# A decoder layer on one core: other waits from the merge to the experts, and another order in the final stage

## The chip, the core and the metric

The kernel runs on one core of a Trainium2 chip. Five engines work side by side and meet at semaphores: PE (TensorE: matrix products and transposes), DVE (VectorE), ACT (ScalarE), POOL (GpSimd) and SP (SyncE, which here only issues transfers). PEld is PE's loading of weights. Transfers are started by SP, ACT or POOL and are carried out by 16 DMA engines. The metric is the device time of one execution in microseconds (us).

## The reference

One step of a decoder layer for 1024 prompt tokens and 64 sample tokens (8 sequences of 8), width 1024. Cut to what the change touches:

```
h   = LayerNorm(alpha * x + mix @ w_out)            # mix: RWKV-7 and retention groups
cl  = h @ router_coarse_w + b                       # 4 groups: the best one
fl  = h @ router_fine_w + b                         # 4 experts in it: the best two
ffn = sum over the two experts e: gate_e * (silu(h @ w1_e) * (h @ w3_e)) @ w2_e   # 16 experts, width 256
h   = LayerNorm(alpha * h + ffn)
ple = (p @ w_ple) * sigmoid(h @ w_ple_gate)         # p: 256 columns for each token
out = h + RMSNorm(ple)
```

Everything is float32. The kernel makes a float32 product from three float16 products (high x high, high x low, low x high).

## The kernel before, in words

Tokens stand in nine tiles of 128 rows (TILES = 9): eight of the prompt (NT = 8) and one with the 64 sample rows. The program is a row of stages; each is a block in which every engine has its own instruction stream, written out by hand, and all engines meet when a block ends. A `Signal` is a semaphore; `at(t, j)` is its value after the j-th increment in tile t. The stages are the input projection, the mixer, and then these four:

**Merge** (`merge`, L1709). For each tile PE multiplies the mixer's output with w_out (`mix`), DVE adds the residual and normalizes (`tile`, L1893; `normalize`, L1695; POOL computes the power -1/2 in the middle), PE transposes the result (`turn`, L1836), ACT evicts it (L1875), PE multiplies it with the router's weights (`router`, L1843), and DVE adds the bias and stores the logits (L1904 and L1905). On DVE the logits of tile t stand last in `tile(t)`, ahead of the work of tile t + 1, and they wait for the router's product.

**Route** (`route`, L1918). SP first loads the constants `rc` (L1963), then the weights of the first two experts (`weights.early` = 2). DVE waits for `rc` (L2010) and goes through some 60 small operations: group, two experts, and a slot for each token and expert in a list that is sorted by expert. POOL then scatters the rows of h to `sorted_h`.

**Experts** (`experts`, L2101). The sorted list has 32 tiles of 128 slots. POOL loads the first four tiles of rows (L2173), then constants of the final stage, then further rows as PE frees their buffers. SP loads the weights of experts 2 and 3 (L2157 and L2158; ring of four), then announces all four to PE (`announce`, L2095: it waits until the weights have landed), and loads each later expert when an older one is finished. PE works through the tiles: transposes (L2197), product with w1 and w3 (L2214), transposes of the hidden values, product with w2 (L2230).

**Finish** (`finish`, L2406). For each tile t:

- POOL gathers the two expert results of each row (`gather`, L2506), SP loads h and p.
- ACT scales the first result (`weighted`, L2570); DVE adds the second (L2611) and the residual (L2614) and normalizes (`norm`).
- PE transposes h (eight transposes, L2551); ACT makes the high halves (L181), DVE the low halves (L186).
- PE multiplies with the gate's weights, 48 products in two banks (L2534), and ACT takes the tanh of each bank (L2594).
- PE multiplies p with w_ple, 12 products (`embed` on PE), for the next tile.
- DVE multiplies gate and embedding (L2627), ACT sums the squares (`square`, L2580), POOL takes the power (L2514), DVE scales and adds h (L2633), SP stores.

Each engine runs `step(t)` for one tile after the other; tile 0, the last two and a loop of two steps between. On PE a step is: transposes of t, gate of t (both banks), embedding of t + 1. On DVE it is: norm of t, low halves of t, result of t - 1 (L2627 to L2633), split of p of t + 1. On ACT: high halves of t, squares of t - 1, `weighted` and split of p of t + 1, then both tanhs of t. The buffers h and q (result) are two each, by t % 2.

Of the kernel before, what the change touches and what calls it, by code (L numbers as in the profile page):

```python
# [39 lines left out]
P = 128  # L40
D = 1024
# [1667 lines left out]
def merge(nc, soft, x_rows, shift_p, shift_s, yT_d, wo, wo_in, w_router, vec2, ident_d, ident, halves, h_rows, h_dram, logits):  # L1709
# [7 lines left out]
    with ExitStack() as ctx:  # L1717
# [36 lines left out]
        with nc.Block() as block:  # L1754
# [132 lines left out]
            def _(dve):  # L1887
# [3 lines left out]

                def tile(t, u, i, ahead):
# [11 lines left out]
                    dve.wait_ge(router_p.sem, router_p.at(t))  # L1904
                    nc.vector.tensor_tensor(logits[:, t], B[6][:, 0:NG + NE], gb[:, 2 * D:], ALU.add).then_inc(logit_d.sem, 1)  # L1905
# [12 lines left out]
def route(nc, soft, weights, logits, h_rows, rconst, slot_u, weight, tile_expert, done_at, sorted_h):  # L1918
# [8 lines left out]
    with ExitStack() as ctx:  # L1927
# [3 lines left out]
        rc = sb("rc", [P, RC_N])  # L1931
# [16 lines left out]
        const_in = Signal(nc, ctx, "rt_const_in", 1, 16)  # L1948
# [10 lines left out]
        with nc.Block() as block:  # L1959

            @block.sync
            def _(sp):
                sp.dma_start(rc[:], rconst).then_inc(const_in.sem, 16)  # L1963
                for j in range(weights.early):
                    weights.load(sp, j)
# [9 lines left out]
            def _(pe):  # L1975
                pe.wait_ge(step.sem, O_READY)
# [16 lines left out]
            def _(dve):  # L1993
# [16 lines left out]
                dve.wait_ge(const_in.sem, 16)  # L2010
# [90 lines left out]
def experts(nc, soft, weights, ident, tile_expert, done_at, sorted_h, sorted_y, const, w_ple, w_pgate, vec3):  # L2101
# [6 lines left out]
    with ExitStack() as ctx:  # L2108
# [29 lines left out]
        with nc.Block() as block:  # L2138
# [269 lines left out]
def finish(nc, soft, const, ident, halves, h_dram, slot_u, weight, sorted_y, pT_d, out_d):  # L2408
# [4 lines left out]
    with ExitStack() as ctx:  # L2413
# [11 lines left out]
        pT, h1, h, q = two("pT", [P, KP, P]), two("h1", [P, D]), two("h", [P, D]), two("q", [P, D])  # L2425
# [24 lines left out]
        out_s = [sig(f"out_s{u}", 1, 16, primed=True) for u in range(2)]  # L2450

        with nc.Block() as block:

            def steps(eng, step):

                step(0, 0, 0, True)
                with eng.Fori(0, NT // 2 - 1) as i:
                    step(2 * i + 1, 1, i, True)
                    step(2 * i + 2, 0, i + 1, True)
                step(NT - 1, 1, NT // 2 - 1, True)  # L2460
                step(NT, 0, NT // 2, False)

            def first(t):
                return isinstance(t, int) and t == 0

            @block.sync
            def _(sp):
# [6 lines left out]
                def store(t, u):  # L2474
                    sp.wait_ge(q_d.sem, q_d.at(t))
                    sp.dma_start(out_d[t], q[u][:]).then_inc(out_s[u].sem, 16)

                for u in range(2):
                    out_s[u].prime(sp)
                    load_p(u, u)  # L2480
                    load_h(u, u)
                with sp.Fori(0, NT // 2 - 1) as i:
                    for u in range(2):
                        t = 2 * i + u
# [4 lines left out]
                        store(t, u)  # L2489
                sp.wait_ge(p_d.sem, p_d.at(NT - 2))  # L2490
                load_p(NT, 0)
                sp.wait_ge(h_d.sem, h_d.at(NT - 2, 2))
                load_h(NT, 0)
                store(NT - 2, 0)
                store(NT - 1, 1)
                store(NT, 0)
                sp.wait_ge(out_s[0].sem, out_s[0].at(NT // 2))
                sp.wait_ge(out_s[1].sem, out_s[1].at(NT // 2 - 1))

            @block.gpsimd  # L2500
            def _(pool):
# [27 lines left out]
            def _(pe):  # L2529
# [14 lines left out]
                def step(t, u, k, more):  # L2544
                    pe.wait_ge(h_d.sem, h_d.at(t))
                    for half in range(2):
                        if not first(t):
                            pe.wait_ge(turn_d.sem, turn_d.at(t - 1, half + 1))
                        for c in range(4):
                            n = 4 * half + c  # L2550
                            m = nc.tensor.transpose(turn_b[half][:, c * P:(c + 1) * P], h[u][:, n * P:(n + 1) * P], ident[:])  # L2551
                        m.then_inc(turn_p.sem, 1)
                    pe.wait_ge(turn_d.sem, turn_d.at(t))
                    for half in range(2):
                        if not first(t):
                            pe.wait_ge(tanh_a.sem, tanh_a.at(t - 1, half + 1))
                        three(gate_b[half], hh[u], hl[u], wgh, wgl, KD, half).then_inc(gate_p.sem, 1)
                    if more:
                        embed(t + 1, 1 - u)
# [3 lines left out]
                steps(pe, step)  # L2563

            @block.scalar
            def _(act):
# [11 lines left out]
                def square(t, u):  # L2578
                    act.wait_ge(q_d.sem, q_d.at(t, 2))
                    nc.scalar.activation(junk[:], q[u][:], ACT.Square, accum_out=ssq[u][:]).then_inc(sq_a.sem, 1)  # L2580

                def step(t, u, k, more):
                    for half in range(2):
                        act.wait_ge(turn_p.sem, turn_p.at(t, half + 1))
                        split_hi(nc.scalar, hh[u][:, 4 * half:4 * half + 4], turn_b[half][:].rearrange("p (k t) -> p k t", t=P), 1.0).then_inc(turn_a.sem, 1)
                    if not first(t):
                        square(t - 1, 1 - u)
                    if more:
                        weighted(t + 1, 1 - u, k + u)
                        split_p(t + 1, 1 - u, k + u)  # L2590
                    act.wait_ge(out_s[u].sem, out_s[u].at(k, 0))
                    for half in range(2):
                        act.wait_ge(gate_p.sem, gate_p.at(t, half + 1))
                        nc.scalar.activation(q[u][:, 512 * half:512 * half + 512], gate_b[half][:], ACT.Tanh, scale=0.5 / W_SCALE).then_inc(tanh_a.sem, 1)  # L2594

                split_p(0, 0, 0)
                weighted(0, 0, 0)
                steps(act, step)
# [3 lines left out]
            def _(dve):  # L2602
                stt = nc.vector.scalar_tensor_tensor

                def norm(t, u, k):

                    if not first(t):
                        dve.wait_ge(q_d.sem, q_d.at(t - 2))
# [5 lines left out]
                    stt(h[u][:], h1[u][:], ALPHA, y0[u][:], ALU.mult, ALU.add).then_inc(h_d.sem, 1)  # L2614
                    dve.wait_ge(h_d.sem, h_d.at(t, 2))
                    normalize(nc.vector, h_d, t, 2, h[u][:], stats, mv, rs[:], rs_g, h[u][:], gb[:, 0:D], gb[:, D:2 * D])
# [5 lines left out]
                def embed(t, u):  # L2622

                    for half in range(2):
                        c = slice(512 * half, 512 * half + 512)
                        dve.wait_ge(tanh_a.sem, tanh_a.at(t, half + 1))
                        stt(q[u][:, c], q[u][:, c], 1.0, ple_b[2 * u + half][:], ALU.add, ALU.mult).then_inc(q_d.sem, 1)  # L2627
                    dve.wait_ge(sq_a.sem, sq_a.at(t))
                    nc.vector.tensor_scalar(var2[:], ssq[u][:], 1.0 / D, (2 * W_SCALE) ** 2 * LN_EPS, ALU.mult, ALU.add).then_inc(q_d.sem, 1)
                    nc.vector.tensor_tensor(q[u][:], q[u][:], gb[:, 2 * D:], ALU.mult).then_inc(q_d.sem, 1)  # L2630
                    dve.wait_ge(q_d.sem, q_d.at(t, 4))
                    dve.wait_ge(rr_g.sem, rr_g.at(t))
                    stt(q[u][:], q[u][:], rr[:], h[u][:], ALU.mult, ALU.add).then_inc(q_d.sem, 1)  # L2633

                def step(t, u, k, more):
                    norm(t, u, k)
                    for half in range(2):
                        dve.wait_ge(turn_a.sem, turn_a.at(t, half + 1))
                        r = slice(4 * half, 4 * half + 4)
                        split_lo(nc.vector, hl[u][:, r], turn_b[half][:].rearrange("p (k t) -> p k t", t=P), 1.0, hh[u][:, r]).then_inc(turn_d.sem, 1)  # L2640
                    if not first(t):
                        embed(t - 1, 1 - u)
                    if more:
                        split_p(t + 1, 1 - u)
# [3 lines left out]
                steps(dve, step)  # L2648
                embed(NT, 0)
# [7 lines left out]
def program(nc, a, o):  # L2657
# [7 lines left out]
    with ExitStack() as soft:  # L2665
# [8 lines left out]
        with ExitStack() as ctx:  # L2674
# [8 lines left out]
            merge(nc, soft, a["x_rows"], o["shift_p"], o["shift_s"], yT_d, arena.w_out(), wo_in, a["w_router"], a["vec2"], a["ident"], ident, halves, h_rows, h_dram, logits)  # L2683

            const = FinishConstants(nc, soft, ctx, h_rows)
            with ExitStack() as ring:
                weights = ExpertWeights(nc, ring, arena, ws)
                route(nc, soft, weights, logits, h_rows, a["rconst"], slot_u, weight, tile_expert, done_at, sorted_h)
# [63 lines left out]
```

## Time and profile before

| | |
|---|---|
| median of 3 runs | 1655.24 us (1654.49 to 1660.4) |
| profiled execution | 1659.6 us, span 1657.9 us |
| PE busy | 1416.1 us (85%) |
| DVE busy | 964.2 us (58%) |
| ACT busy | 488.8 us (29%) |
| POOL busy | 450.8 us (27%) |
| granted PE clock, mean | 0.93 |

The span runs from the first to the last instruction of one execution; 1.7 us of its time lie outside. Busy shares are means over stages with different limits, so they do not say what a change in one stage is worth. For that a reader takes the timeline of one engine in that stage: start, length, the operation with its line, and in brackets how long the engine was idle before it and what ended the wait. The transposes and products of PE are pipelined: the length shown for one includes its way through the array, so that of a run is less than the sum.

### The profile page before, as it was taken

The numbers are of one execution on the slowest core, as the hardware profiler recorded it, in microseconds if no ns is written. First come the engines' busy times: TensorE is split into PE (matmuls) and PEld (weight loads), VectorE is DVE, ScalarE is ACT, GpSimd is POOL, SyncE is SP. The second block draws the span as 40 slices with busy tenths as digits, with TensorE's granted clock in tenths as the row PEclk, the third lists the DMA queues.
The fourth block names the chain that finished last, engine by engine and source line by source line (L and its number), as shares of the span: only waits on it lengthen the run. The fifth ranks groups of instructions, "written<-read, shape, count | busy, mean of one in ns | idle before, by whom it ended". The sixth has DMA issues, their size and how long they took to land. (4 is left out here: it accounts for less than half of the span.)

```text
span 1657.9 us, 25533 instructions
## 1 busy us (share of the span) xinstructions
PE 1416.1 (85%) x9026; PEld 933.1 (56%) x9027; DVE 964.2 (58%) x1534; ACT 488.8 (29%) x785; POOL 450.8 (27%) x439
## 2 busy tenths in 40 slices
PE   6999999778898888789888858992299999986897
PEld 3555566457787777678777724552155555533443
DVE  5465544268778597687968565444034343345775
ACT  3233334233333333334323113220033233232232
POOL 0122222132735347164462111111301000002321
PEclk9999999879999899999999759995599999997999
DMA  9899999896442324414330062325979899323431
GB/s 390 314 365 376 360 344 331 288 356 237 158 157 72 138 102 157 158 51 157 102 100 14 2 230 110 114 80 218 344 276 347 341 349 350 127 103 122 148 131 45
DMA packets 108911, 338.37 MB, mean 204 GB/s; under 512 B 9744, under 2 KB 43152, under 8 KB 106136
## 3 DMA queue, kind: packets, MB, share of 16 engines
q1 hardware_dynamic: 63000, 169.07, 27.6%
q0 software_dynamic: 31136, 114.57, 19.1%
q10 hardware_dynamic: 14688, 53.48, 8.9%
q8 instruction: 65, 1.06, 0.3%
q14 instruction: 22, 0.18, 0.0%
HBM read 204.18 MB, written 132.94 MB: 203 GB/s over the span
## 5 line engine op out<-in xcount | busy, mean ns | idle before, releaser
L303 PE MATMUL pj_ps<-pj_wh,pj_xh 128*128 128x448 f16 (+1 forms) x576 | 196.5, 341 | 14.3 <-DVE pj_wl L186 14.3
L303 PE MATMUL pj_ps<-pj_wl,pj_xh 128*128 128x448 f16 (+1 forms) x576 | 196.3, 341 | 0.0
L303 PE MATMUL pj_ps<-pj_wh,pj_xl 128*128 128x448 f16 (+1 forms) x576 | 196.3, 341 | 0.0
L1617 POOL TENSOR_TENSOR mx_ET<-mx_G,arena 128x512 f32<-128x512 f32 x80 | 132.8, 1683 | 132.2 <-ACT mx_G L1093 126.9
L2214 PE MATMUL ex_ps<-ex_w,ex_xh 128*128 x512 | 154.3, 383 | 2.6 <-issue 1.6
L186 DVE SCALAR_TENSOR_TENSOR pj_xT<-pj_xT 128x1024 f16<-128x1024 f32 x61 | 74.7, 1225 | 98.9 <-ACT pj_xT L181 98.8
L842 PE MATMUL mx_ps<-mx_M,mx_ET 128*128 128x128 f32 x672 | 89.5, 286 | 24.6 <-POOL mx_ET L1617 14.3
L181 ACT ACTIVATE pj_xT<-pj_xT 128x1024 f16<-128x1024 f32 x61 | 64.4, 1056 | 147.4 <-DMA pj_xT<-in_wx 136.7
L857 PE MATMUL mx_ps<-mx_X,mx_MT 128*128 128x128 f32 x656 | 91.6, 283 | 18.4 <-ACT mx_X L1103 18.4
L842 PEld LDWEIGHTS mx_ps<-mx_M,mx_ET 128*128 128x128 f32 x672 | 80.9, 196 | 38.3 <-POOL mx_ET L1617 30.6
L2534 PE MATMUL fi_gate<-h_rows,fi_hh 128*128 128x512 f16 x288 | 87.3, 385 | 14.0 <-DVE fi_hl L186 14.0
L2214 PE MATMUL ex_ps<-ex_w,ex_xl 128*128 x256 | 98.0, 383 | 0.0
L857 PEld LDWEIGHTS mx_ps<-mx_X,mx_MT 128*128 128x128 f32 x656 | 80.5, 193 | 28.2 <-ACT mx_X L1103 23.8
L2320 DVE SCALAR_TENSOR_TENSOR ex_th<-ex_th,ex_ps 128x256 f32<-128x256 f32 x32 | 13.5, 421 | 131.6 <-ACT ex_th L2278 131.6
L303 PEld LDWEIGHTS pj_ps<-pj_wh,pj_xh 128*128 128x128 f16 x576 | 56.6, 98 | 59.3 <-issue 14.8
L860 PE MATMUL mx_ps<-mx_MT,mx_X 128*128 128x128 f32 x672 | 88.9, 276 | 0.0
L1103 ACT COPY mx_X<-mx_ps 128x512 f32<-128x512 f32 x84 | 47.4, 583 | 127.7 <-PE mx_ps L842 126.4
L320 POOL DMA_DIRECT2D pj_xT<-in_wx x61 | 32.4, 532 | 186.5 <-DMA ws<-pj_xT 159.7
L2214 PEld LDWEIGHTS ex_ps<-ex_w,ex_xh 128*128 128x128 f16 x512 | 50.5, 99 | 57.8 <-issue 5.5
L303 PEld LDWEIGHTS pj_ps<-pj_wh,pj_xl 128*128 128x128 f16 x576 | 56.6, 98 | 45.5 <-issue 1.1
L303 PEld LDWEIGHTS pj_ps<-pj_wl,pj_xh 128*128 128x128 f16 x576 | 56.6, 98 | 45.4 <-issue 0.9
L860 PEld LDWEIGHTS mx_ps<-mx_MT,mx_X 128*128 128x128 f32 x672 | 82.0, 193 | 0.0
(429 smaller groups left out, 3034.8 us busy)
## 6 DMA issues: line engine op xcount, KB each, us to landing
ex_w<-ws SPq DMA_DIRECT2D x16, 2048.0 KB, 10.6
pj_xT<-in_wx POOLq DMA_DIRECT2D x61, 512.0 KB, 6.2
ws<-pj_xT POOLq DMA_DIRECT2D x61, 512.0 KB, 6.9
mx_s0T<-in_wx ACTq DMA_DIRECT2D x35, 512.0 KB, 4.7
ws<-mx_r ACTq DMA_DIRECT2D x35, 512.0 KB, 2.9
sorted_h<-mx_zero SPq DMA_DIRECT2D x32, 512.0 KB, 8.7
arena<-ws SPq DMA_DIRECT2D x16, 1024.0 KB, 14.1
ex_x<-sorted_h POOLq DMA_DIRECT2D x32, 512.0 KB, 7.8
```

The costliest lines, as they stand in the source:

```text
L181: return act.activation(hi, x, ACT.Copy, scale=scale)
L186: return dve.scalar_tensor_tensor(lo, x, scale, hi, ALU.mult, ALU.subtract)
L303: mm = nc.tensor.matmul(bank[b][:, 0:width], x[:, m, k], packed(y, u, mixed)[:, k], start=(k == 0 and n == 0), stop=(k == KD - 1 and n == 2))
L320: pool.dma_start(raw[c % ring], wx[c]).then_inc(raw_in[c % ring], 16)
L842: m = mm(B[2 + g][:, h * P:(h + 1) * P], ET[g][:, h], M[g][:, h], start=True, stop=True)
L857: m = mm(B[4 + g][:, h * P:(h + 1) * P], MT[g][:, h], X[g][:, h], start=True, stop=True)
L860: m = mm(B[6 + g][:, h * P:(h + 1) * P], X[g][:, h], MT[g][:, h], start=True, stop=True)
L1103: cp(X[g][:], B[2 + g][:].rearrange("p (h t) -> p h t", t=P)).then_inc(x_a.sem, 1)
L1617: tt(ET[g][:], G[:, g::2, 0], m, ALU.mult).then_inc(et_g.sem, 1)
L2214: m = mm(B[u][:], a[u][:, k], w, start=(k == 0 and n == 0), stop=(k == KD - 1 and n == 2))
L2320: nc.vector.scalar_tensor_tensor(th[u][:], th[u][:], 1.0, B[u][:, 0:FE], ALU.add, ALU.mult).then_inc(hid_d.sem, 1)
L2534: m = nc.tensor.matmul(bank[:], x[:, k], w[:, k, cols], start=(k == 0 and n == 0), stop=(k == blocks - 1 and n == 2))
```

## The change

It has two parts.

From merge to experts: the logits of tile 7 are added in tile 8's work, after its normalization. The load of `rc` moves into the merge's SP stream, with a signal of its own (`rc_in`), and PE and DVE wait for that signal in `route`. In `experts` SP announces the two early experts at once, then waits until the second tile of rows has landed (`x_in[1]`), and only then loads experts 2 and 3.

In the final stage: PE's order becomes first bank of the gate of t, transposes of t + 1, second bank of t, embedding of t + 1; the embeddings of tiles 0 and 1 stand at the start. h and q have three buffers. ACT, DVE, POOL and SP get orders to go with it, and all loops are written out.

```diff
@@ merge, sync
+                sp.dma_start(rc[:], rconst).then_inc(rc_in.sem, 16)
@@ merge, vector: tile
+                def logits_of(t):
+                    dve.wait_ge(router_p.sem, router_p.at(t))
+                    nc.vector.tensor_tensor(logits[:, t], B[6][:, 0:NG + NE], gb[:, 2 * D:], ALU.add).then_inc(logit_d.sem, 1)
...
-                    dve.wait_ge(router_p.sem, router_p.at(t))
-                    nc.vector.tensor_tensor(logits[:, t], B[6][:, 0:NG + NE], gb[:, 2 * D:], ALU.add).then_inc(logit_d.sem, 1)
+                    if isinstance(t, int) and t == NT:
+                        logits_of(NT - 1)
+                    if not (isinstance(t, int) and t == NT - 1):
+                        logits_of(t)
@@ route
-                sp.dma_start(rc[:], rconst).then_inc(const_in.sem, 16)
...
+                pe.wait_ge(rc_in.sem, 16)
                 pe.wait_ge(step.sem, O_READY)
...
-                dve.wait_ge(const_in.sem, 16)
+                dve.wait_ge(rc_in.sem, 16)
@@ experts, sync
+                for e in range(weights.early):
+                    weights.announce(sp, e)
+                sp.wait_ge(x_in[1].sem, 16)
                 for e in range(weights.early, AHEAD):
                     weights.load(sp, e)
-                for e in range(AHEAD):
+                for e in range(weights.early, AHEAD):
                     weights.announce(sp, e)
@@ finish, buffers
-        pT, h1, h, q = two("pT", [P, KP, P]), two("h1", [P, D]), two("h", [P, D]), two("q", [P, D])
+        pT, h1 = two("pT", [P, KP, P]), two("h1", [P, D])
+        h, q = ([sb(f"{n}{r}", [P, D]) for r in range(3)] for n in ("h", "q"))
@@ finish, sync
+                for t in range(TILES):
+                    u = t % 2
+                    if t + 2 < TILES:
                         sp.wait_ge(p_d.sem, p_d.at(t))
                         load_p(t + 2, u)
                         sp.wait_ge(h_d.sem, h_d.at(t, 2))
                         load_h(t + 2, u)
...
+                    if t > 0:
+                        store(t - 1)
+                store(NT)
@@ finish, gpsimd
-                for t in range(1, TILES):
-                    power(t)
-                    if t + 2 < TILES:
-                        gather(t + 2, t % 2)
-                    power2(t - 1)
+                for t in range(TILES):
+                    if t + 1 < TILES:
+                        power(t + 1)
+                    if t > 0:
+                        power2(t - 1)
+                    if t + 3 < TILES:
+                        gather(t + 3, (t + 3) % 2)
                 power2(NT)
@@ finish, tensor: turn(t) holds the transposes, gated(t, half) one bank of the gate
                 embed(0, 0)
-                steps(pe, step)
+                embed(1, 1)
+                turn(0)
+                for t in range(TILES):
+                    gated(t, 0)
+                    if t < NT:
+                        turn(t + 1)
+                    gated(t, 1)
+                    if 0 < t < NT:
+                        embed(t + 1, (t + 1) % 2)
@@ finish, scalar: turned(t) makes the high halves, tanh(t, half) one bank's tanh
                 split_p(0, 0, 0)
+                split_p(1, 1, 0)
                 weighted(0, 0, 0)
-                steps(act, step)
+                turned(0)
+                weighted(1, 1, 0)
+                for t in range(TILES):
+                    act.wait_ge(out_s[t % 3].sem, out_s[t % 3].at(t // 3, 0))
+                    tanh(t, 0)
+                    if t < NT:
+                        turned(t + 1)
+                        if t > 0:
+                            split_p(t + 1, (t + 1) % 2, (t + 1) // 2)
+                    if t > 0:
+                        square(t - 1, (t - 1) % 2)
+                    tanh(t, 1)
+                    if t + 2 < TILES:
+                        weighted(t + 2, t % 2, t // 2 + 1)
                 square(NT, 0)
@@ finish, vector: gated(t) is L2627, added(t) L2629 to L2633, turned(t) the low halves
                 split_p(0, 0)
-                steps(dve, step)
-                embed(NT, 0)
+                split_p(1, 1)
+                norm(0, 0, 0)
+                turned(0)
+                for t in range(TILES):
+                    if t < NT:
+                        norm(t + 1, (t + 1) % 2, (t + 1) // 2)
+                    if t > 0:
+                        gated(t - 1)
+                    if t < NT:
+                        turned(t + 1)
+                        if t > 0:
+                            split_p(t + 1, (t + 1) % 2)
+                    if t > 0:
+                        added(t - 1)
+                gated(NT)
+                added(NT)
```

## Rows read from the trace of the kernel before

**Rows 1.** The page's head: span and instructions.
```profile
span 1657.9 us, 25533 instructions
```

**Rows 2.** Timeline, DVE: start us, length, line, operation, [idle before <- what ended it].
```profile
1123.83 0.18 DVE L1905 TENSOR_TENSOR logits<-mg_ps,mg_gb 128x20 f32<-128x20 f32 x1 [7.82 <-PE mg_ps L1843]
1123.95 1.28 DVE L1899 SCALAR_TENSOR_TENSOR mg_h<-mg_x,mg_ps 128x512 f32<-128x512 f32 x2
...
1136.33 0.18 DVE L1905 TENSOR_TENSOR logits<-mg_ps,mg_gb 128x20 f32<-128x20 f32 x1 [6.34 <-PE mg_ps L1843]
...
1139.38 0.19 DVE L2013 TENSOR_REDUCE rt_cmax<-logits 128x9 f32<-128x36 f32 x1 [2.88 <-DMA rt_rc<-in_rconst]
...
1510.51 0.43 DVE L186 SCALAR_TENSOR_TENSOR fi_pl<-fi_pT,fi_ph 128x256 f16<-128x256 f32 x1 [0.65 <-ACT fi_ph L181]
...
1628.70 1.28 DVE L2611 SCALAR_TENSOR_TENSOR fi_y<-fi_y,weight 128x1024 f32<-128x1024 f32 x1
...
1634.70 1.28 DVE L1706 SCALAR_TENSOR_TENSOR fi_h<-fi_h,fi_rs,fi_gb 128x1024 f32<-128x1024 f32 x1 [0.52 <-POOL fi_rs L2510]
```

**Rows 3.** Timeline, ACT, end of the merge.
```profile
1120.71 1.07 ACT L1875 COPY mg_hs<-mg_ps 128x512 f32<-128x512 f32 x2 [3.62 <-PE mg_ps L1836]
```

**Rows 4.** Timeline, SP: issues of loads (SPq: its queue).
```profile
1136.78 0.35 SPq L1963 DMA_DIRECT2D rt_rc<-in_rconst  x1
...
1182.81 0.37 SPq L2091 DMA_DIRECT2D ex_w<-ws  x1
...
1223.28 0.37 SPq L2091 DMA_DIRECT2D ex_w<-ws  x1
```

**Rows 5.** Timeline, POOL, start of the experts.
```profile
1183.29 2.19 POOL L2173 DMA_DIRECT2D ex_x<-sorted_h  x4 [7.07 <-POOLq L1959]
```

**Rows 6.** Timeline, PE: merge, experts, then the final stage.
```profile
1130.04 1.97 PE L1836 MATMUL mg_ps<-ident,mg_h 128*128 128x128 f32 x8 [6.25 <-DVE mg_h L1706]
...
1191.07 1.97 PE L2197 MATMUL ex_ps<-ident,ex_x 128*128 128x128 f32 x8 [43.81 <-DMA ex_x<-sorted_h]
...
1524.97 1.04 PE L2551 MATMUL fi_turn<-ident,fi_h 128*128 128x128 f32 x8
...
1636.04 1.09 PE L2551 MATMUL fi_turn<-ident,fi_h 128*128 128x128 f32 x8
...
1648.86 0.38 PE L2534 MATMUL fi_gate<-h_rows,fi_hl 128*128 128x512 f16 x1
```

**Rows 7.** Windows: stretch, us, busy PE, PEld, DVE, ACT, POOL; PEclk, DMA, GB/s.
```profile
1218.00:1222.00 4.00, 4.00 (x24) 2.33 (x23) 1.78 (x4) 1.54 (x4) 0.53 (x1) 1.00 0.03 12
...
1507.00:1655.00 148.00, 127.45 (x600) 59.47 (x598) 101.18 (x143) 41.74 (x70) 37.28 (x30) 0.97 0.30 101
```

**Rows 8.** Chain that ended last, final stage: start us, us, what.
```profile
1607.29 10.53 PE fi_gate L2534 x48
1617.82 2.59 PE fi_ple L2534 x12
```

**Rows 9.** Tile mg_yT: 512 KB loads by POOL in the merge.
```profile
DMA to landing us min/median/max: 4.0/4.2/7.5
```

**Rows 10.** Tile ex_x: the 512 KB loads of the experts' rows.
```profile
DMA to landing us min/median/max: 3.5/7.8/20.9
```

**Rows 11.** DMA queues, 1184 to 1190: packets, MB, share (q1: SP's, q0: POOL's).
```profile
q1 hardware_dynamic: 402, 1.65, 75.4%
q0 software_dynamic: 120, 0.49, 19.8%
```

**Rows 12.** Timeline, ACT, final stage.
```profile
1508.54 0.60 ACT L181 ACTIVATE fi_hh<-fi_turn 128x512 f16<-128x512 f32 x1 [0.26 <-PE fi_turn L2551]
...
1509.04 1.14 ACT L2570 ACTIVATE fi_y<-fi_y,weight 128x1024 f32<-128x1024 f32 x1
...
1517.46 0.60 ACT L2594 ACTIVATE fi_q<-fi_gate 128x512 f32<-128x512 f32 x1 [6.98 <-PE fi_gate L2534]
...
1649.28 0.60 ACT L2594 ACTIVATE fi_q<-fi_gate 128x512 f32<-128x512 f32 x1 [4.52 <-PE fi_gate L2534]
```

More of the change, by code:

```diff
@@ L1915, in _, with route @@
                 loop(dve, tile)
-def route(nc, soft, weights, logits, h_rows, rconst, slot_u, weight, tile_expert, done_at, sorted_h):
+def route(nc, soft, weights, logits, h_rows, rc, rc_in, slot_u, weight, tile_expert, done_at, sorted_h):
     n = TILES
@@ L2449, in finish @@
         rr_g = sig("rr_g", 1)
-        out_s = [sig(f"out_s{u}", 1, 16, primed=True) for u in range(2)]
+        out_s = [sig(f"out_s{r}", 1, 16, primed=True) for r in range(3)]
         with nc.Block() as block:
[L2454 to L2464, printed above, removed]
             @block.sync
@@ L2488, in _ @@
                         load_h(t + 2, u)
[L2489 to L2498, printed above, removed]
+                    if t > 0:
+                        store(t - 1)
+                store(NT)
+                for r in range(3):
+                    sp.wait_ge(out_s[r].sem, out_s[r].at((NT - r) // 3))
             @block.gpsimd
@@ L2542, in embed, with turn @@
                         three(ple_b[2 * u + half], ph[u], pl[u], wph, wpl, KP, half).then_inc(ple_p.sem, 1)
-                def step(t, u, k, more):
+                def turn(t):
                     pe.wait_ge(h_d.sem, h_d.at(t))
                     for half in range(2):
-                        if not first(t):
+                        if t > 0:
                             pe.wait_ge(turn_d.sem, turn_d.at(t - 1, half + 1))
@@ L2550, in step, with gated @@
                             n = 4 * half + c
-                            m = nc.tensor.transpose(turn_b[half][:, c * P:(c + 1) * P], h[u][:, n * P:(n + 1) * P], ident[:])
+                            m = nc.tensor.transpose(turn_b[half][:, c * P:(c + 1) * P], h[t % 3][:, n * P:(n + 1) * P], ident[:])
                         m.then_inc(turn_p.sem, 1)
+                def gated(t, half):
+                    u = t % 2
                     pe.wait_ge(turn_d.sem, turn_d.at(t))
[L2554 to L2559, printed above, removed]
+                    if t > 0:
+                        pe.wait_ge(tanh_a.sem, tanh_a.at(t - 1, half + 1))
+                    three(gate_b[half], hh[u], hl[u], wgh, wgl, KD, half).then_inc(gate_p.sem, 1)
                 const.wait(pe)
                 embed(0, 0)
-                steps(pe, step)
+                embed(1, 1)
[7 more added lines that the diff above has]
+                        embed(t + 1, (t + 1) % 2)
             @block.scalar
@@ L2579, in square, with turned, tanh @@
                     act.wait_ge(q_d.sem, q_d.at(t, 2))
-                    nc.scalar.activation(junk[:], q[u][:], ACT.Square, accum_out=ssq[u][:]).then_inc(sq_a.sem, 1)
-                def step(t, u, k, more):
+                    nc.scalar.activation(junk[:], q[t % 3][:], ACT.Square, accum_out=ssq[u][:]).then_inc(sq_a.sem, 1)
+                def turned(t):
                     for half in range(2):
                         act.wait_ge(turn_p.sem, turn_p.at(t, half + 1))
[L2585 to L2594, printed above, removed]
+                        split_hi(nc.scalar, hh[t % 2][:, 4 * half:4 * half + 4], turn_b[half][:].rearrange("p (k t) -> p k t", t=P), 1.0).then_inc(turn_a.sem, 1)
+                def tanh(t, half):
+                    act.wait_ge(gate_p.sem, gate_p.at(t, half + 1))
+                    nc.scalar.activation(q[t % 3][:, 512 * half:512 * half + 512], gate_b[half][:], ACT.Tanh, scale=0.5 / W_SCALE).then_inc(tanh_a.sem, 1)
                 split_p(0, 0, 0)
+                split_p(1, 1, 0)
                 weighted(0, 0, 0)
-                steps(act, step)
+                turned(0)
[12 more added lines that the diff above has]
+                        weighted(t + 2, t % 2, t // 2 + 1)
                 square(NT, 0)
@@ L2605, in norm @@
                 def norm(t, u, k):
-                    if not first(t):
-                        dve.wait_ge(q_d.sem, q_d.at(t - 2))
+                    if t > 2:
+                        dve.wait_ge(q_d.sem, q_d.at(t - 3))
                     dve.wait_ge(y0_a.sem, y0_a.at(t))
@@ L2635, in step @@
[L2635 to L2644, printed above, removed]
+                    stt(x, x, rr[:], h[t % 3][:], ALU.mult, ALU.add).then_inc(q_d.sem, 1)
```

42 lines of the change are left out of this document (24 added, 18 removed).

## The prediction

> **What bounds the kernel now.** I read the page first: a span of 1657.9 us [rows 1] out of 1659.6 us for that execution, so 1.7 us lie outside the span. The change touches only what comes after the mixer, so I then read four joints by the timeline, one engine at a time. Reader, look at what ends each engine's idle time.
>
> At the end of the merge, DVE adds tile 7's logits at 1123.83, after 7.82 us of waiting for PE, and only then starts the residual of tile 8 [rows 2]. ACT had evicted tile 7's second transpose by 1120.71 + 1.07 = 1121.78 [rows 3]. The logits of tile 8 end at 1136.51 and the merge with them; the next stage's first act is a load issued at 1136.78, and routing's first reduction waits for that load until 1139.38 [rows 2, 4].
>
> When routing has ended, SP issues the weights of experts 2 and 3 from 1182.81, POOL the token rows from 1183.29, and PE's first transpose waits for the rows until 1191.07 [rows 4 to 6]. From there PE has work without a gap: the window at 1218 shows it busy for 4.00 of 4.00 us, and the DMA engines idle (0.03) [rows 7].
>
> In the final stage tile t's transposes start at 1524.97 for t = 1 and at 1636.04 for t = 8 [rows 6]: (1636.04 - 1524.97) / 7 = 15.87 us a tile. PE's own work in a tile is less: 48 products of the gate 10.53 us, 12 of the embedding 2.59 [rows 8], 8 transposes 1.04 [rows 6]. The two matmul figures contain one drain at the end of a run: 10.53 / 48 puts a step near 0.216, so a bank of 24 takes 5.18, the pair 10.36, and about 0.17 is drain; likewise the transposes hold PE 0.87. That is 13.82 us. Over the stage PE is busy for 127.45 and DVE for 101.18 of 148 us [rows 7]: neither is full. What bounds it is a ring: a tile's normalization, transposes, splits, the previous tile's result, and only then the next normalization, all in order on DVE.
>
> **Part 1, merge.** Tile 8's DVE work no longer stands behind the logits of tile 7. Its other waits are x (long loaded), tile 8's products (PE finished them before tile 7's transposes) and ACT's eviction at 1121.78 [rows 3]. So it starts at about 1121.83 instead of 1123.95 [rows 2]: 2.12 us. The moved addition (0.18) lands after the normalization, while PE transposes tile 8; the router of tile 8 needs it and ACT's evictions, and the latter are later. The transposes stay slow: they took 1.97 us after an idle time of 6.25, 1.09 in the final stage [rows 6], which is half clock (1.2 of 2.4 GHz), and an idle time of 4.1 us may still end in it; keeping full clock would give 1.97 - 1.09 = 0.9 more and as much again in the router. I take 2.1 (bounds 1.9 and 4).
>
> **Part 2, constants of routing.** The load goes into the merge, where SP has nothing else to issue, and is hidden. DVE then starts when the block change lets it. SP passed it 0.27 us after the logits [rows 2, 4]; POOL's first issue in the experts stands 0.48 behind SP's [rows 4, 5]. So DVE starts between 1136.55 and 1137.26, I take 1136.9: 1139.38 - 1136.9 = 2.5 us (2.1 to 2.8). The waits on PE and DVE are met on arrival. All of routing and the experts 0 and 1's weight loads move with it.
>
> **Part 3, token rows before weights.** SP now announces experts 0 and 1 (landed during routing), waits for the second block of rows, then loads experts 2 and 3. Queued behind this wait on SP: those four loads, two announcements, and expert 4's load. The first rows took 1191.07 - 1183.29 = 7.78 us to land. A load of the same 512 KB on the same queue, with no weights beside it, takes 4.0 to 4.2; rows later in the experts take 3.5 at best [rows 9, 10]. With 4.1: a gain of 3.7 us (bounds 0.3, the slowest such load of 7.5, and 4.3). In the stretch 1184 to 1190 SP's queue moved 1.65 MB and POOL's 0.49 [rows 11]: the weights did take the rows' place.
>
> The Trainium skill's page "DMA: Bandwidth & Descriptors", section "Queues, rings and completion order", speaks against the size of this: a DMA engine takes turns between the queues that have work, packet by packet. By it the rows would have had half the engines' time and lost only about another 512 KB's worth. This trace does not show half: 0.49 against 1.65 MB is under a quarter [rows 11]. An even split is a rival below.
>
> Cost of the wait: weights 2 and 3 start at about 1188.4 in the old times instead of 1182.81. All transfers that were queued then had landed by 1218 [rows 7], and their stream now begins 4.6 us earlier (parts 1 and 2), with the rows at its head; so it ends near 1213.4, and expert 4's load, issued at 1223.28 when PE had finished expert 0 [rows 4], is wanted 2.1 + 2.5 + 3.7 = 8.3 us earlier, at 1215. Covered by 1.6 us; without that cover it only eats the lead of later loads.
>
> **Part 4, final stage.** New order on PE: gate(t) half 0, transposes(t+1), gate(t) half 1, embedding(t+1). On ACT the weighting of tile t+2's rows comes after the tanh of gate(t) half 1, and DVE's normalization of t+2 starts with that weighted tile. This closes a new ring from one tile's transposes to the next's: transposes 0.87, half 1 5.18, drain 0.17, to the tanh's start 0.04 (1649.28 after the last product's end at 1649.24 [rows 6, 12]), tanh to next ACT operation 0.50 (1508.54 to 1509.04), weighting 1.14 [rows 12], to DVE 0.03 (an allowance like the one to PE), normalization 1634.70 + 1.28 - 1628.70 = 7.28 [rows 2], to PE 1636.04 - 1635.98 = 0.06. Sum 15.27 us a tile. PE's 13.82 fits into it with 1.45 to spare, and DVE's: its 101.18 us over nearly nine tiles are some 11.5 each, and result, split and final addition all stand between one normalization and the next. The waits for POOL's power lie inside the 7.28. The rows' gather now follows the second power on POOL; it still has over half a tile before its reader. SP stores a tile's result one round later and loads behind it; a third buffer and 8 us cover that.
>
> Start: tile 1's embedding goes ahead of tile 0's transposes, into PE's wait for the first gather. Tile 1's weighting ends at 1509.04 + 1.14 = 1510.18 [rows 12]; DVE was idle until 1510.51 on a split that is now done earlier [rows 2]. Normalization from 1510.21, transposes(1) at 1510.21 + 7.28 + 0.06 = 1517.55, just behind gate(0) half 0, whose tanh started at 1517.46 [rows 12]; before 1524.97. That is 7.42 earlier.
>
> Transposes(8): 1517.55 + 7 x 15.27 = 1624.44, against 1636.04. End: before, the last tanh started 13.24 after transposes(8). Now 0.87 + 5.18 (half 1 of gate 7) + 2.59 + 10.36 + 0.17 + 0.04 = 19.21: at 1643.65 instead of 1649.28. Behind it the tail is as before. Gain 5.6 us: 7.4 at the start, 7 x 0.60 = 4.2 on the way, less 6.0 at the end, since the early transposes no longer shorten the last tile.
>
> **Sum.** 2.1 + 2.5 + 3.7 + 5.6 = 13.9 us. The profiled execution would become 1659.6 - 13.9 = 1645.7. It stands 4.4 above the median of the runs shown, 1655.24; from the median I get 1641.3 us.
>
> **Rivals.**
> - The rows gain little from going alone. An even split would have cost them the time of another 512 KB, at the 0.49 + 1.65 MB in 6 us of [rows 11] 1.5 us; then part 3 gives 1.5 instead of 3.7, the sum is 11.7 and the time 1643.5. For it: one load of 7.5 without weights [rows 9, 10]. Against: the shares of [rows 11].
> - The final stage's ring is not shortened, because some hop of it (an ACT operation squeezed in before the weighting) costs 0.6 more. Then 15.87 stays: transposes(8) at 1628.64, last tanh 1647.85, a gain of 1.4, and in all 9.7: 1645.5. For it: the new ring is only 0.60 shorter. Against: every term is a row.
> - PE becomes the bound: the weighting gets ahead of the tanh. 13.82 a tile: transposes(8) at 1614.3, last tanh 1633.5, a gain of 15.8, in all 24.1: 1631.1. Against: ACT's order is written out.
> - Slower: PE's idle time before each transpose, now in the middle of a gate product, lets the clock fall. At half clock a tile's 13.82 us of PE become 27.6. Two such tiles decide it: 1641.3 + 27.6 = 1668.9. For it: after 6.25 us idle the clock was half [rows 6]. Against: the old stage had about 20 us of idle PE and a mean of 0.97, the start of it cold [rows 7], and the new gap, 1.45, is one per tile.
>
> **Chances.** Forecast 0.66, with its own range of 1638 to 1644; even split 0.12; ring not shortened 0.10; PE bound 0.04; clock 0.04; 0.04 for a smaller loss not named. Within 0.5% (8.3 us, about what a measurement here tells from no change) the time must stay above 1646.9; only parts of the second and third case together, or the unnamed, get there. Faster 0.90, same 0.06, slower 0.04. The range 1636.5 to 1646.5 takes in the first three cases, the part 1 bound with full clock, and leaves out the PE bound and the clock.
>
> **What would show it.** Right: logits(7) after tile 8's last normalization step; routing's first reduction within 0.8 us of the logits; PE's first expert transpose some 4 us after the rows' issue, and SP's weights after it; transposes 15.3 apart in the final stage, PE waiting for DVE's normalization, DVE's first step of it for ACT's weighting, and that behind the second tanh. Wrong: transposes 13.8 or 15.9 apart, a granted clock below 1 there, rows landing after 6 us or more, or PE waiting for an expert's weights.

## The result and the profile after

| | before | changed |
|---|---|---|
| median (range, runs) | 1659.63 us (1654.49 to 1663.15, 5) | 1646.95 us (1642.86 to 1647.78, 5) |
| profiled execution | 1659.6 us | 1642.86 us |
| granted PE clock, mean | 0.93 | 0.936 |

The ratio is 0.993, with a 95% interval of 0.991 to 0.995: the changed kernel is faster by 0.5 to 0.9%. The forecast of 1641.3 and its range, which ends at 1646.5, lie below the measured median. The runs of before now number five, and their median is 4.4 us above that of the three from which the forecast was taken.

The page of the changed kernel begins:

```profile
span 1641.2 us, 25336 instructions
```

The spans differ by 1657.9 [rows 1] - 1641.2 = 16.7 us, more than the medians do, so each part is read from one event to the next inside one trace, never from absolute times. The timeline of DVE after (start, length, line, operation, idle before and what ended it), first the merge's end, then a late round of the final stage:

```profile
1117.13 1.28 DVE L1904 SCALAR_TENSOR_TENSOR mg_h<-mg_x,mg_ps 128x512 f32<-128x512 f32 x2 [5.86 <-ACT mg_hs L1876]
...
1123.09 0.17 DVE L1895 TENSOR_TENSOR logits<-mg_ps,mg_gb 128x20 f32<-128x20 f32 x1
...
1129.51 0.18 DVE L1895 TENSOR_TENSOR logits<-mg_ps,mg_gb 128x20 f32<-128x20 f32 x1 [6.25 <-PE mg_ps L1844]
...
1130.00 0.19 DVE L2018 TENSOR_REDUCE rt_cmax<-logits 128x9 f32<-128x36 f32 x1 [0.32 <-PEq L1754]
...
1484.38 1.28 DVE L2622 SCALAR_TENSOR_TENSOR fi_y<-fi_y,weight 128x1024 f32<-128x1024 f32 x1 [5.59 <-ACT fi_y L2572]
...
1544.21 1.28 DVE L2622 SCALAR_TENSOR_TENSOR fi_y<-fi_y,weight 128x1024 f32<-128x1024 f32 x1 [1.78 <-ACT fi_y L2572]
...
1550.23 1.28 DVE L1706 SCALAR_TENSOR_TENSOR fi_h<-fi_h,fi_rs,fi_gb 128x1024 f32<-128x1024 f32 x1 [0.53 <-POOL fi_rs L2503]
```

The timeline of ACT after: the eviction of tile 7's second transpose, then the weighting of tile 0, the second tanh of tile 1, that of tile 2 with the weighting behind it, and the last tanh:

```profile
1115.96 1.07 ACT L1876 COPY mg_hs<-mg_ps 128x512 f32<-128x512 f32 x2 [3.61 <-PE mg_ps L1837]
...
1483.20 1.15 ACT L2572 ACTIVATE fi_y<-fi_y,weight 128x1024 f32<-128x1024 f32 x1 [4.87 <-DMA fi_y<-sorted_y,slot_u]
...
1527.05 0.60 ACT L2591 ACTIVATE fi_q<-fi_gate 128x512 f32<-128x512 f32 x1 [4.87 <-PE fi_gate L2528]
...
1542.47 0.60 ACT L2591 ACTIVATE fi_q<-fi_gate 128x512 f32<-128x512 f32 x1 [3.19 <-PE fi_gate L2528]
1542.96 1.14 ACT L2572 ACTIVATE fi_y<-fi_y,weight 128x1024 f32<-128x1024 f32 x1
...
1632.46 0.60 ACT L2591 ACTIVATE fi_q<-fi_gate 128x512 f32<-128x512 f32 x1 [3.49 <-PE fi_gate L2528]
```

The start of the experts after, from the timelines of POOL (the rows) and of SP (the weights), and the final stage's first load by SP:

```profile
1174.28 2.19 POOL L2181 DMA_DIRECT2D ex_x<-sorted_h  x4 [7.40 <-POOLq L1964]
...
1179.17 0.37 SPq L2096 DMA_DIRECT2D ex_w<-ws  x1
...
1473.70 0.34 SPq L2466 DMA_DIRECT2D fi_pT<-in_pT  x1
```

The timeline of PE after: the transposes of tile 8 in the merge, the first transposes of the experts, then those of tiles 1, 2, 3, 4 and 8 in the final stage:

```profile
1123.22 1.97 PE L1837 MATMUL mg_ps<-ident,mg_h 128*128 128x128 f32 x8 [4.17 <-DVE mg_h L1706]
...
1177.87 1.97 PE L2205 MATMUL ex_ps<-ident,ex_x 128*128 128x128 f32 x8 [39.92 <-DMA ex_x<-sorted_h]
...
1502.89 1.09 PE L2545 MATMUL fi_turn<-ident,fi_h 128*128 128x128 f32 x8 [0.24 <-DVE fi_h L1706]
...
1518.23 1.97 PE L2545 MATMUL fi_turn<-ident,fi_h 128*128 128x128 f32 x8 [3.89 <-DVE fi_h L1706]
...
1536.15 1.10 PE L2545 MATMUL fi_turn<-ident,fi_h 128*128 128x128 f32 x8 [1.37 <-DVE fi_h L1706]
1551.57 1.09 PE L2545 MATMUL fi_turn<-ident,fi_h 128*128 128x128 f32 x8 [1.37 <-DVE fi_h L1706]
...
1613.21 1.09 PE L2545 MATMUL fi_turn<-ident,fi_h 128*128 128x128 f32 x8 [1.34 <-DVE fi_h L1706]
```

Windows after (stretch, us, busy PE, PEld, DVE, ACT, POOL; granted clock, DMA share, GB/s): around tile 2's transposes, then six us out of these two by themselves, then the steady rounds:

```profile
1514.00:1518.00 4.00, 0.34 (x2) 0.00 (x0) 3.38 (x7) 0.60 (x1) 1.54 (x1) 0.82 0.00 0
1518.00:1527.00 9.00, 8.77 (x33) 4.58 (x34) 5.70 (x9) 2.53 (x5) 3.39 (x3) 0.70 0.15 19
1517.00:1523.00 6.00, 4.77 (x16) 2.78 (x17) 4.88 (x8) 2.53 (x5) 0.56 (x1) 0.50 0.00 0
1530.00:1620.00 90.00, 81.79 (x399) 39.05 (x397) 71.62 (x103) 26.77 (x47) 25.56 (x20) 1.00 0.34 111
```

What the reader is to see, event to event, with the rows of before that answer:

| stretch | before | changed | gain |
|---|---|---|---|
| eviction's end (start + 1.07) to tile 8's logits [rows 2, 3] | 14.55 | 12.48 | 2.07 |
| logits to routing's first reduction [rows 2] | 3.05 | 0.49 | 2.56 |
| reduction to POOL's issue of the rows [rows 2, 5] | 43.91 | 44.28 | -0.37 |
| that issue to PE's first transpose [rows 5, 6] | 7.78 | 3.59 | 4.19 |
| first normalization step to last tanh, final stage [rows 12] | 150.17 | 148.08 | 2.09 |

In the last row the trace of before has the first normalization step at 1499.11, and 1649.28 - 1499.11 = 150.17. The timeline of DVE before:

```profile
1499.11 1.29 DVE L2611 SCALAR_TENSOR_TENSOR fi_y<-fi_y,weight 128x1024 f32<-128x1024 f32 x1 [8.75 <-ACT fi_y L2570]
```

This row scatters too. front_only below, with the same final stage as before, takes 151.00 in it; the five traces with the new stage as changed take 148.1 to 148.5. So the gain of 2.09 may as well be 2.9.

Most of the rest of the 16.7 us is not the change. 4.7 of it was there before the merge's end: the eviction of tile 7 begins at 1115.96 instead of 1120.71 [rows 3]. Of the edits only the load of `rc` runs earlier, at 984.72, and before it the merge's first load already stood at 981.96 instead of 986.99. In another execution of the same edits up to that point, fill_gap below, the eviction begins at 1120.29. The mixer scatters by that much from run to run. Between the experts' first transpose and the final stage's first load the changed kernel took 295.83 us, and the seven experiments built on it up to there 295.4 to 296.5 (before: 296.47); from that load to the first normalization step it took 10.68, and the other kernels with the new stage 10.1 to 11.6 (the old stage: 11.57 in before, 12.48 in front_only). The differences in these two stretches (0.64 and 0.89 between the two traces) are no larger than the spread among those runs, so they are not told apart from it.

The final stage is the surprise. Its transposes were to be 15.27 us apart. They are 15.34 apart from tile 1 to 2, then 17.92, and from tile 3 on (1613.21 - 1536.15) / 5 = 15.41. The 17.92 has a mark of its own: tile 2's transposes hold PE for 1.97 instead of 1.09 us, behind an idle time of 3.89, and the granted clock around them is 0.82 and 0.70.

### The profile page after: what moved, and what is told of

It reads as the page before. It is cut to its first block and busy times, and to the rows that moved or that the text cites. A ratio compares the mean times of both kernels' runs of the same rounds, so it can differ in the third digit from the quotient of the medians.

```text
span 1641.2 us, 25336 instructions
## 1 busy us (share of the span) xinstructions
PE 1408.8 (86%) x9026; PEld 926.9 (56%) x9027; DVE 966.4 (59%) x1534; ACT 487.2 (30%) x785; POOL 451.7 (28%) x439
## 3 DMA queue, kind: packets, MB, share of 16 engines
q1 hardware_dynamic: 63000, 169.07, 27.6%
```

## The experiments

Four kernels (logits_back, rc_back, no_row_wait, fill_gap) were run once each; their times lie between 1644.91 and 1648.69, beside one run of before at 1656.88, and the mixer's scatter makes them useless for steps of 2 to 4 us. These four are read from event to event. The other four were timed beside runs of the kernel before, 17 in all, median 1657.31.

**front_only**: the changed kernel with the final stage of before.

```diff
 merge, route, experts: as changed
-finish: as changed
+finish: as before (step(t) loops, two buffers for h and q)
```

> The changed kernel with the old final stage: only the four edits from merge to experts. Theory: logits 2.1, constants 2.6, rows before weights 4.2, and 0.6 that the experts' PE gains by leaving its half clock earlier, less 0.4 in the scatter: some 9 us less than the kernel before. Rival: what the front gives is partly noise of the mixer, which came 4.7 us earlier in the one profile; then 5 us or less. The final stage's transposes stand 15.9 apart by both.

Measured 1647.18 us (1644.25 to 1650.4, 6 runs), ratio 0.9933 (0.9918 to 0.9949): 11 us by the ratio, 10.1 by the medians. The interval is 8.5 to 13.6 us: it holds the 9 that were expected and leaves out the rival's 5. The old final stage's transposes stand 15.9 apart again. The three parts from merge to experts carry most of the change.

**finish_only**: the kernel before with the new final stage alone.

```diff
 merge, route, experts: as before
-finish: as before
+finish: as changed
```

> The kernel before with the new final stage alone. Theory: from tile 0's first normalization step to the last tanh 148.1 us as in the changed kernel, against 150.2 before; some 2 to 3 us less than the kernel before. By the prediction's own sum it would be 5.6 less.

Measured 1655.17 us (1651.99 to 1658.62, 12 runs), ratio 0.9982 (0.9972 to 0.9992): 3.0 us by the ratio, 2.1 by the medians. From the first normalization step (1500.06) to the last tanh (1648.17) it is 148.11 us, as expected. The stage alone is worth about half of the forecast 5.6. The timeline of PE in it, transposes of tiles 1 to 3, has the same gap and the same slow transposes without the edits ahead of it:

```profile
1518.56 1.10 PE L2537 MATMUL fi_turn<-ident,fi_h 128*128 128x128 f32 x8 [0.23 <-DVE fi_h L1706]
...
1533.91 1.97 PE L2537 MATMUL fi_turn<-ident,fi_h 128*128 128x128 f32 x8 [3.89 <-DVE fi_h L1706]
...
1551.84 1.10 PE L2537 MATMUL fi_turn<-ident,fi_h 128*128 128x128 f32 x8 [1.37 <-DVE fi_h L1706]
```

**embed_back**: tile 1's embedding goes back behind the second half of gate(0), where it fills 2.59 us of PE's wait for tile 2.

```diff
                 embed(0, 0)
-                embed(1, 1)
                 turn(0)
...
-                    if 0 < t < NT:
+                    if t < NT:
                         embed(t + 1, (t + 1) % 2)
```

> The changed kernel with tile 1's embedding back between the gate of tile 0 and that of tile 1, instead of at the start. Theory (half clock after the long gap): PE's gap before the transposes of tile 2 falls from 3.89 to about 1.4 us, these transposes take 1.1 instead of 1.97, transposes 2 to 3 stand 15.4 apart instead of 17.9, and the kernel is 2.5 us faster than the changed one. Rival (tile 1 is slow for another reason, in the start-up of ACT and DVE): 17.9 stays and nothing is gained.

Measured 1643.27 us (1640.07 to 1646.68, 6 runs), ratio 0.9911 (0.9896 to 0.9926). The timeline of PE, transposes of tiles 1 to 3:

```profile
1502.99 1.09 PE L2545 MATMUL fi_turn<-ident,fi_h 128*128 128x128 f32 x8 [0.76 <-DVE fi_h L1706]
1518.34 1.09 PE L2545 MATMUL fi_turn<-ident,fi_h 128*128 128x128 f32 x8 [1.30 <-DVE fi_h L1706]
1533.76 1.09 PE L2545 MATMUL fi_turn<-ident,fi_h 128*128 128x128 f32 x8 [1.38 <-DVE fi_h L1706]
```

The gap is 1.30 instead of 3.89, tile 2's transposes take 1.09, tile 3's come 15.42 later. From the first normalization step (1484.49) to the last tanh (1630.08) it is 145.59 us instead of 148.08: 2.49 back, from moving one embedding. (By the medians it is 3.7 below the changed kernel, which was not timed beside it.)

**fill_gap**: does the clock make the 2.5 us, or the order? Tile 1's embedding stays at the start, and its 12 products are computed a second time in the gap, into the same banks. This is extra work that changes no value and that nobody waits for.

```diff
                     gated(t, 1)
+                    if t == 0:
+                        for half in range(2):
+                            three(ple_b[2 + half], ph[1], pl[1], wph, wpl, KP, half)
```

> The changed kernel with 12 more products on PE behind the gate of tile 0: tile 1's embedding once more, into the same banks, with no signal; nothing else moves. Theory (the long gap lets the clock fall): PE's gap before the transposes of tile 2 falls from 3.89 to about 1.4 us, they take 1.1 us, and transposes 2 to 3 stand 15.4 apart instead of 17.9, though PE does more. Rival (not the clock): 17.9 or more.

Measured 1644.91 us (one run). The timeline of PE, tiles 2 and 3, and the windows around tile 2:

```profile
1522.75 1.09 PE L2545 MATMUL fi_turn<-ident,fi_h 128*128 128x128 f32 x8 [1.30 <-DVE fi_h L1706]
1538.16 1.09 PE L2545 MATMUL fi_turn<-ident,fi_h 128*128 128x128 f32 x8 [1.37 <-DVE fi_h L1706]
```

```profile
1518.00:1523.00 5.00, 3.69 (x18) 1.62 (x17) 4.38 (x8) 0.60 (x1) 1.54 (x1) 1.00 0.00 0
1523.00:1532.00 9.00, 9.00 (x47) 4.48 (x46) 6.32 (x9) 4.06 (x7) 3.38 (x3) 1.00 0.27 61
```

The clock is 1.00 in both windows, the transposes are 15.41 apart, and the stage takes 145.58 us (1488.90 to 1634.48), like embed_back. Useless products in the idle time are worth 2.5 us. So PE's idleness costs these 2.5 us, through the clock, and no dependency does.

**weight_first**: on ACT, the weighting of tile t + 2's rows goes ahead of the second tanh of tile t.

```diff
-                    tanh(t, 1)
                     if t + 2 < TILES:
                         weighted(t + 2, t % 2, t // 2 + 1)
+                    tanh(t, 1)
```

> The changed kernel with ACT's weighting of tile t + 2 ahead of the second tanh of tile t. Theory (the ring tanh, weighting, normalization, transposes sets the 15.4): without it PE is the bound, transposes 13.8 to 14.0 apart, PE's gap before them under 0.3 us, last tanh some 16 us earlier than in the changed kernel. Rival (DVE's own stream or POOL's powers set the pace): 15.0 or more a tile, at most 4 us gained.

Measured 1627.49 us (1625.48 to 1631.83, 5 runs), ratio 0.9817 (0.98 to 0.9835): the fastest of all, 30 us below before, and 19 below the median of the changed kernel, which was not timed beside it. The timelines of PE (transposes of tiles 1 to 4 and 8) and of DVE (a normalization's first step), and a window in which PE has no idle time left:

```profile
1503.63 1.10 PE L2545 MATMUL fi_turn<-ident,fi_h 128*128 128x128 f32 x8 [0.36 <-DVE fi_h L1706]
...
1514.93 1.04 PE L2545 MATMUL fi_turn<-ident,fi_h 128*128 128x128 f32 x8
1528.75 1.04 PE L2545 MATMUL fi_turn<-ident,fi_h 128*128 128x128 f32 x8
1542.57 1.04 PE L2545 MATMUL fi_turn<-ident,fi_h 128*128 128x128 f32 x8
...
1597.87 1.04 PE L2545 MATMUL fi_turn<-ident,fi_h 128*128 128x128 f32 x8
...
1535.12 1.28 DVE L2622 SCALAR_TENSOR_TENSOR fi_y<-fi_y,weight 128x1024 f32<-128x1024 f32 x1
```

```profile
1520.00:1600.00 80.00, 80.00 (x396) 39.06 (x394) 70.08 (x99) 25.21 (x46) 26.05 (x21) 1.00 0.43 140
```

From tile 2 on the transposes are 13.82 us apart, PE's own work as it was added up from [rows 6, 8]; from tile 1 to 2, where the embedding is missing, it is 11.30. And the stage takes 131.95 us (1485.12 to 1617.07), 16.1 less than the changed kernel's. In that window DVE's normalization no longer waits for ACT's weighting, and PE not for DVE. The ring through ACT was the bound.

**logits_back**: tile 7's logits are again added at the end of tile 7's work.

```diff
-                    if isinstance(t, int) and t == NT:
-                        logits_of(NT - 1)
-                    if not (isinstance(t, int) and t == NT - 1):
-                        logits_of(t)
+                    logits_of(t)
```

> The changed kernel with tile 7's logits back at the end of tile 7's work. Theory: tile 8's residual starts just behind logits(7) again, about 2.1 us after ACT's second eviction of tile 7 instead of at once, and the time from that eviction to logits(8) grows from 12.4 to 14.5 us. Rival (the end of the merge is set by the last store of h): it stays 12.4.

The timelines of ACT and DVE:

```profile
1116.38 1.07 ACT L1876 COPY mg_hs<-mg_ps 128x512 f32<-128x512 f32 x2 [3.62 <-PE mg_ps L1837]
...
1119.51 0.18 DVE L1895 TENSOR_TENSOR logits<-mg_ps,mg_gb 128x20 f32<-128x20 f32 x1 [7.82 <-PE mg_ps L1844]
...
1132.00 0.18 DVE L1895 TENSOR_TENSOR logits<-mg_ps,mg_gb 128x20 f32<-128x20 f32 x1 [6.34 <-PE mg_ps L1844]
```

Tile 7's logits stand ahead again, behind 7.82 us of waiting. From the eviction's end to tile 8's logits it is 14.55 us, as before; the changed kernel has 12.48. Part 1 is worth 2.07.

**rc_back**: the load of `rc` goes back to the head of routing.

```diff
 merge, sync
-                sp.dma_start(rc[:], rconst).then_inc(rc_in.sem, 16)
 route, sync
+                sp.dma_start(rc[:], rconst).then_inc(rc_in.sem, 16)
```

> The changed kernel with the load of the routing constants back at the start of routing. Theory: from logits(8) to the first reduction 3.0 us instead of 0.49. Rival (the block change alone takes that long): under 1 us.

The timeline of DVE:

```profile
1132.42 0.18 DVE L1894 TENSOR_TENSOR logits<-mg_ps,mg_gb 128x20 f32<-128x20 f32 x1 [6.25 <-PE mg_ps L1843]
1135.48 0.19 DVE L2018 TENSOR_REDUCE rt_cmax<-logits 128x9 f32<-128x36 f32 x1 [2.88 <-DMA rc<-in_rconst]
```

3.06 us instead of 0.49, and the 2.88 of waiting for the load are back. Part 2 is worth 2.57.

**no_row_wait**: SP no longer waits for the rows; the early announcements stay.

```diff
                 for e in range(weights.early):
                     weights.announce(sp, e)
-                sp.wait_ge(x_in[1].sem, 16)
                 for e in range(weights.early, AHEAD):
```

> The changed kernel without SP's wait for the second tile of rows, so that the weights of experts 2 and 3 are issued ahead of the rows again; early announcements stay. Theory: from POOL's issue to PE's first transpose 7.8 us instead of 3.6. Rival (the engines share evenly between the queues): 5.1, that is 1.5 more. Rival (the early announcements did it): 3.6.

The timelines of POOL and PE, and the DMA queues from 1174 to 1182 (packets, MB, share):

```profile
1174.33 2.19 POOL L2180 DMA_DIRECT2D ex_x<-sorted_h  x4 [7.13 <-POOLq L1964]
...
1182.16 1.97 PE L2204 MATMUL ex_ps<-ident,ex_x 128*128 128x128 f32 x8 [43.91 <-DMA ex_x<-sorted_h]
```

```profile
q1 hardware_dynamic: 461, 1.89, 67.1%
q0 software_dynamic: 174, 0.65, 20.0%
```

In the same stretch the changed kernel's window has POOL's queue alone (SP's weights, issued at 1179.17, move nothing in it yet):

```profile
q0 software_dynamic: 588, 2.35, 77.1%
```

The rows take 7.83 us to PE's first transpose instead of 3.59. The wait, and not the earlier announcement, makes the 4.2. How the weights cost the rows this time is seen when the stretch is cut in two, at 1179. The queues of no_row_wait, first from 1174 to 1179, then from 1179 to 1182:

```profile
q1 hardware_dynamic: 305, 1.25, 75.5%
q0 software_dynamic: 12, 0.05, 2.4%
...
q1 hardware_dynamic: 156, 0.64, 53.1%
q0 software_dynamic: 162, 0.60, 49.3%
```

POOL's queue moves next to nothing until 4.2 us after its issue, and from then on as much as SP's.

## Why the prediction missed, point by point

**Part 1, right.** 2.07 measured, 2.1 predicted. Tile 8's residual starts behind ACT's eviction (1117.13 after 1115.96 + 1.07 = 1117.03), tile 7's logits stand behind the normalization, and tile 8's transposes still hold PE for 1.97 us, at half clock (0.50 granted), behind 4.17 us of idle time, as assumed.

**Part 2, right.** 2.56 against 2.5; DVE starts 0.49 after the logits began.

**Part 3, right in its price, wrong in its reading of the queues.** 4.19 against 3.7: alone, the rows land in 3.59 us, near the fastest load of [rows 10], 3.5. The weights follow at 1179.17, and no expert waits for them: the experts last as long as before within 1 us.

The prediction took the 0.49 against 1.65 MB of [rows 11] for an uneven split. The stretch holds two different things. Beside the weights POOL's queue moved its first packet 4.2 us after the issue (at 1187.5 in before, at 1178.5 in no_row_wait), alone 1.2 us after it (at 1175.5 in the changed kernel), each read in stretches of 0.2 us. After that the two queues moved about the same: 0.66 MB to SP's 0.77 from 1187.6 to 1191 in before, 0.60 to 0.64 from 1179 to 1182 in no_row_wait. So of the 4.2 us some 3 are the late start, and only the rest, about 1.2, is the sharing. Why POOL's queue starts late behind SP's loads, no run tested.

The Trainium skill's page "DMA: Bandwidth & Descriptors", section "Queues, rings and completion order", says that a DMA engine takes turns between the queues that have work, a packet at a time. Once both queues move, the traces agree with that (0.60 to 0.64 MB). The rival "even split" had the sharing about right with its 1.5 us, and lacked the late start; so its 3.59 + 1.5 = 5.1 us, an estimate, is out against the 7.83 of no_row_wait.

**Part 4, wrong: 2.1 us instead of 5.6.** From the first normalization step, the prediction placed tile 1's transposes within 0.07 us of where they came. It lost 3.5 us after that. The step that failed is the sentence "the new gap, 1.45, is one per tile": the sum gave every round of the ring the same work on PE and full clock.

- One gap is not 1.45. The same part moved tile 1's embedding to the start of the stage. So between the transposes of tiles 1 and 2 PE has not 13.82 us of work but 13.82 - 2.59 = 11.23, in a ring that still takes 15.3. That leaves about 4.1, and the trace shows 3.89 of idle; weight_first, where the ring is gone, shows the round's work as 11.30. Both numbers stood in the prediction, and they were not put together. In that gap the clock fell to half, 1.2 of 2.4 GHz (0.50 granted from 1517 to 1523): from tile 2's transposes to the second tanh it took 1527.05 - 1518.23 = 8.82 us, against 1542.47 - 1536.15 = 6.32 a tile later. That is the 2.5 us which embed_back and fill_gap give back. The mechanism was named in the rival "slower", but priced there at two whole tiles at half clock, 27.6 us. It came once, for some 7 us, and the 1.37 us gaps of the later tiles left the clock at 1.00.
- The ring is 15.41, not 15.27. Link by link from 1536.15: to the tanh 6.32 (predicted 6.26), to the weighting 0.49 (0.50), the weighting 1.14, to DVE 0.11 (0.03, an allowance), normalization 1551.51 - 1544.21 = 7.30 (7.28), to PE 0.06. Of the 0.15 more, 0.08 is the hop from ACT to DVE and 0.06 the stretch to the tanh. The allowance of 0.03 holds for tiles 0 to 2 of the same trace (1484.38 after 1483.20 + 1.15 = 1484.35); the hop is 0.11 from tile 3 on, in every trace of the new stage in which DVE waits for the weighting. From tile 3 on DVE also waits at that place for the result of tile t - 3 (`if t > 2`); whether this second wait makes the difference, no run tested. With 0.07 in the first interval the seven intervals lost 0.07 + 6 x 0.15, about 0.95.

Together 2.5 + 0.95 is the 3.5, but for 0.05. The links themselves, their order and the end (last tanh 19.25 after tile 8's transposes, predicted 19.21) were right.

**The base.** The sum, 13.9, was put under a median of three runs, 1655.24. Five runs gave 1659.63 and the 17 beside the experiments 1657.31. The measured median lies 5.6 us above the forecast: 4.4 of that is the base, and 1.2 is the sum against the difference of the medians, 12.7. That the sum came so close to this difference is in part luck. Read from event to event the parts add up to 2.07 + 2.56 - 0.37 + 4.19 + 2.09 = 10.5 us, 3.4 less than the sum, and the interval of the ratio holds 8 to 15 us. What lies between 10.5 and 12.7 is not told apart from scatter.

**Two readings without consequence.** PE was not busy without a gap from the experts' first transposes on: from 1191 to 1206 of before it was busy for 11.81 of 15 us. And DVE's work in a tile was put at some 11.5 us; in the steady rounds of the changed kernel it is 71.62 of 90 us (window 1530 to 1620), which makes 12.3 in 15.41. Both still fit where the prediction needed them.

**The rivals.** "The ring is not shortened" was close in time (1645.5) and wrong: 15.41 is shorter than 15.87. "PE becomes the bound" did not happen, since ACT's order stood as written, but its pace was exact: with the weighting ahead of the tanh the tiles are 13.82 apart. Its price was not: the stage gains 150.17 - 131.95 = 18.2 instead of 15.8, because the round from tile 1 to 2 takes 11.30 there, the same missing embedding.

## What to carry to other kernels

When work is moved out of an idle stretch, add up what is left of PE's work in that one round, and not only in the average round: the first rounds of a software pipeline can have gaps of their own, and one of 3.89 us cost 2.5 us more in clock. In a ring across engines, look for an operation that stands behind another on an in-order engine without needing it: exchanging two ACT operations took 1.6 us out of every tile, and more in all than the whole change had brought. Cut a window where a transfer starts before reading a share from it: a mean over a start and a steady part is neither. Take the base from as many runs as can be had, and read small steps from event to event in one trace.

## What the runs showed of the hardware

- PE's granted clock fell in one idle stretch of 3.89 us (0.50 from 1517 to 1523) and stayed at 1.00 through idle stretches of 1.37 us in each of the next tiles. Extra products in that stretch kept it at 1.00.
- With SP's weight loads issued 0.33 us ahead of POOL's row loads, POOL's queue moved its first packet 4.2 us after its issue, instead of 1.2 alone. From then on both queues moved about the same (0.60 MB and SP's 0.64 in 3 us).
- The hop from ACT's end to DVE's start took 0.03 us for tiles 0 to 2 of the final stage and 0.11 from tile 3 on. ACT started 0.04 behind the end of PE's last product [rows 6, 12], an end which the profile models.
